# Low parts of key and receptance weights on VectorE, and four output blocks advanced together behind the recurrence

## What was changed

It does two things. For the key and receptance blocks GpSimd makes only the high parts; VectorE subtracts the low parts, in a new order among its mixing, scan and key passes, and ScalarE's key passes are spread over more steps. Behind the recurrence, output blocks 2 and 3 get buffers of their own (`pH`, `pL`) as blocks 0 and 1 had, and all four advance with each tile of y; their raw weights are loaded ahead of the second load of X, VectorE makes the low parts of blocks 0, 1 and 4, and GpSimd those of 2, 3 and 5. The gates use more PSUM banks and are made before the first tile of y, and all eight output blocks have a bank each.

```diff
     oL = at("oL", [P, 2, DT, P], zone(5, 8192), F32R)
+    pH = at("pH", [P, 2, DT, P], zone(9), F32R)
+    pL = at("pL", [P, 2, DT, P], zone(9, 8192), F32R)
     YH = at("YH", full, zone(1), F32R)
...
             APART[START["rwkv_o"] + e] = oH[:, e, :, :], oL[:, e, :, :]
+            APART[START["rwkv_o"] + 2 + e] = pH[:, e, :, :], pL[:, e, :, :]
         FREED = {2: 1, 4: 2, 5: 3, 6: 5, 7: 5}
...
             pre = START["rwkv_o"] // RAW
-            with sp.Fori(1, pre) as i:
+            with sp.Fori(1, pre + 1) as i:
                 rest(0, RAW, i)
...
             sp.dma_start(X[:, :, :], xT).then_inc(S("x_again"), 16)
-            with sp.Fori(pre, NBLK // RAW) as i:
+            with sp.Fori(pre + 1, NBLK // RAW) as i:
                 rest(0, RAW, i)
...
                     pool.wait_ge(S("blk"), b - (SPL - 1))
-                elif b - START["rwkv_o"] in (0, 1):
+                elif b - START["rwkv_o"] in range(4):
                     pool.wait_ge(S("rec_done"), 1)
-                elif b - START["rwkv_o"] in (2, 3):
-                    pool.wait_ge(S("blk"), START["rwkv_o"])
                 elif b in FREED:
...
+            def lo_apart(b, j):
+
+                hi, lo = APART[b]
+                pool.tensor_tensor(lo, raw[:, j, :].rearrange("p (k m) -> p k m", k=DT), hi.bitcast(F32), ALU.subtract)\
+                    .then_inc(S("split_ready"), 1)
+
             def split_lo(j, a, z, b=None):
...
                 if isinstance(b, int) and b in APART:
-                    hi, lo = APART[b]
-                    pool.tensor_tensor(lo, raw[:, j, :].rearrange("p (k m) -> p k m", k=DT), hi.bitcast(F32), ALU.subtract)\
-                        .then_inc(S("split_ready"), 1)
+                    lo_apart(b, j)
                 else:
...
-            for b in range(2 * RAW):
+            for b in range(START["k"]):
                 split(b, b % RAW, b // RAW)
-            splits(2 * RAW, START["gate_up"])
+            for b in range(START["k"], START["v"]):
+                split_hi(b, b % RAW, b // RAW)
+            pool.wait_ge(S("split_ready"), START["v"])
+            splits(START["v"], START["gate_up"])
             for n in range(QT):
...
             splits(START["gate_up"], START["rwkv_o"])
-            for b in range(START["rwkv_o"], START["rwkv_o"] + RAW):
-                split(b, b % RAW, b // RAW)
-            splits(START["rwkv_o"] + RAW, START["kv_v"] + 4)
+            y0 = START["rwkv_o"]
+            for b in range(y0, y0 + 4):
+                split_hi(b, b % RAW, b // RAW)
+            pool.wait_ge(S("split_ready"), y0 + 2)
+            lo_apart(y0 + 2, 2)
+            lo_apart(y0 + 3, 3)
+            for b in range(y0 + 4, y0 + 6):
+                split_hi(b, b % RAW, b // RAW)
+            pool.wait_ge(S("split_ready"), y0 + 5)
+            split_lo(1, 0, DT, y0 + 5).then_inc(S("split_ready"), 1)
+            splits(y0 + 6, START["kv_v"] + 4)
...
-            GATE_BANKS = [6, 7, 4]
+            GATE_BANKS = [6, 7, 4, 0, 1, 2, 3, 6]
             g0, y0 = START["gate_up"], START["rwkv_o"]
...
                     pe.wait_ge(S("sg_split"), 1)
-                if e >= 3:
-                    pe.wait_ge(S("gn_aff"), e - 2)
-                acc = ps[:, GATE_BANKS[e % 3], :]
+                if e == 3:
+                    pe.wait_ge(S("gn_c"), DT)
+                if e == 7:
+                    pe.wait_ge(S("gn_aff"), 1)
+                acc = ps[:, GATE_BANKS[e], :]
                 mm = three(acc, (g0 % SPL, e), sgH[:, 0, :], sgL[:, 0, :], True, False)
...
                 acc = ps[:, e, :]
-                pe.matmul(acc, oH[:, e, k, :], YH[:, k, :], start=k == 0, stop=False)
-                pe.matmul(acc, oH[:, e, k, :], YL[:, k, :], start=False, stop=False)
-                mm = pe.matmul(acc, oL[:, e, k, :], YH[:, k, :], start=False, stop=k == DT - 1)
+                wH, wL = APART[y0 + e]
+                pe.matmul(acc, wH[:, k, :], YH[:, k, :], start=k == 0, stop=False)
+                pe.matmul(acc, wH[:, k, :], YL[:, k, :], start=False, stop=False)
+                mm = pe.matmul(acc, wL[:, k, :], YH[:, k, :], start=False, stop=k == DT - 1)
                 if k == DT - 1:
...
-            SPREADS = [2, 3, 5]
+            SPREADS = [5, 4, 7]
             for e in range(5):
                 gate_tile(e)
-            pe.wait_ge(S("gn_c"), DT)
+            pe.wait_ge(S("gn_aff"), 3)
             for i in range(3):
                 spread("gn", i, SPREADS, gnR)
+            for e in range(5, DT):
+                gate_tile(e)
             for k in range(DT):
-                if k + 5 < DT:
-                    gate_tile(k + 5)
                 if k + 3 < DT:
...
                 if k == 0:
-                    ready(y0 + 1)
+                    ready(y0 + 3)
+                    pe.wait_ge(S("gn_aff"), 7)
                 pe.wait_ge(S("y_lo"), k + 1)
-                for e in range(2):
+                for e in range(4):
                     y_apart(e, k)
             pe.wait_ge(*count("gn_used", DT))
-            for e in range(2, DT):
+            for e in range(4, DT):
                 ready(y0 + e)
-                if e >= 4:
-                    pe.wait_ge(S("x_up"), e - 3)
                 for k in range(DT):
-                    mm = three(ps[:, e % 4, :], ((y0 + e) % SPL, k), YH[:, k, :], YL[:, k, :], k == 0, k == DT - 1)
+                    mm = three(ps[:, e, :], ((y0 + e) % SPL, k), YH[:, k, :], YL[:, k, :], k == 0, k == DT - 1)
                 mm.then_inc(S("blk"), 1)
...
+            def key_gained(i):
+                mark(act.activation(KN[:, i, :], Kk[:, i, :], ACT.Copy, scale=vcol("k_k", i)), "kk_raw")
+
+            def key_factor(i):
+                if i >= 2:
+                    act.wait_ge(S("k_scaled"), i - 1)
+                mark(act.activation(kfac[:, i % 2, :], AG[:, i, :], ACT.Identity, scale=vcol("k_a", i), bias=oka[:, i:i + 1]), "k_factor")
+
             mix_prev(0)
...
                     mark(act.activation(sgF[:, :, :], sgF[:, :, :], ACT.Sigmoid), "sg_ready")
-                if 4 <= n < 8:
-                    e = 2 * (n - 4)
+                if n in (4, 5, 7, 9):
+                    e = 2 * (4, 5, 7, 9).index(n)
                     act.wait_ge(*count("scan", e + 2))
...
                     mark(act.activation(DEC[:, e:e + 2, :], DEC[:, e:e + 2, :], ACT.Exp, scale=DECAY), "decay")
-                if n == 9:
+                if n == 10:
                     rkv_read(0)
-                if n == 11:
                     act.wait_ge(S("rkv_read"), 8)
-                    for i in range(DT):
-                        mark(act.activation(KN[:, i, :], Kk[:, i, :], ACT.Copy, scale=vcol("k_k", i)), "kk_raw")
-                if 12 <= n < 20:
-                    i = n - 12
-                    if i >= 2:
-                        act.wait_ge(S("k_scaled"), i - 1)
-                    mark(act.activation(kfac[:, i % 2, :], AG[:, i, :], ACT.Identity, scale=vcol("k_a", i), bias=oka[:, i:i + 1]), "k_factor")
                 if n > 1:
                     mix_hi(n)
+                if n >= 11 and n % 2:
+                    key_gained((n - 11) // 2)
+                if n >= 12 and n % 2 == 0:
+                    key_factor((n - 12) // 2)
+            key_gained(7)
+            key_factor(6)
+            key_factor(7)
             rkv_read(1)
...
                     act.wait_ge(S("blk"), START["gate_up"] + 2)
-                mark(act.activation(G[:, e, :], ps[:, (6, 7, 4)[e % 3], :], ACT.Copy), "gn_aff")
-
-            for e in range(5):
+                mark(act.activation(G[:, e, :], ps[:, (6, 7, 4, 0, 1, 2, 3, 6)[e], :], ACT.Copy), "gn_aff")
+
+            for e in range(6):
                 gate_read(e)
             for i in range(DT):
-                if i + 5 < DT:
-                    gate_read(i + 5)
                 act.wait_ge(S("y_gated"), i + 1)
                 mark(act.activation(YH[:, i, :], tmp[i % 2][:, :], ACT.Copy), "y_hi")
+                if i == 0:
+                    gate_read(6)
+                    gate_read(7)
             norm_squares(1, "m0", "mlp_g", 0, HH)
...
+            def low_part(b):
+
+                j, s = b % RAW, b % SPL
+                dve.wait_ge(S("hi_ready"), b + 1)
+                dve.tensor_tensor(wlo[:, s, :, :], raw[:, j, :].rearrange("p (k m) -> p k m", k=DT),
+                                  whi[:, s, :, :].bitcast(F32), ALU.subtract).then_inc(S("split_ready"), 1)
+
             def gate_lora_a():
...
                 link(dve.tensor_tensor(loS[0:32, 2, :], ps[32:64, 5, :], rstd[32:64, :], ALU.mult), "g_read")
+                low_part(START["k"])
                 link(dve.tensor_tensor(sgF[:, 0, 1:T], sgF[:, 0, 1:T], loS[:, 1, 0:T - 1], ALU.add))
...
             gate_lora_b()
-            for n in range(NMIX):
-                if 0 < n and n + 1 < NMIX:
-                    mix(n + 1)
-                if n > 1:
-                    mix_lo(n)
-                if n == 1:
```

(66 more changed lines are left out.)

## The program it belongs to

```python
def rwkv7_time_mix(h, mu, w_rkv, w0, w1, w2, a0, a1, a2, g1, g2,
                   k_k, k_a, r_k, lnx_w, lnx_b, w_o):
    x_prev = jnp.pad(h[:, :-1], ((0, 0), (1, 0), (0, 0)))
    xx = x_prev - h
    xs = h[None] + xx[None] * mu[:, None, None, :]
    x_r, x_w, x_k, x_v, x_a, x_g = xs[0], xs[1], xs[2], xs[3], xs[4], xs[5]
    rkv = jnp.einsum('pbtd,pde->pbte', jnp.stack([x_r, x_k, x_v]), w_rkv)
    r, k, v = rkv[0], rkv[1], rkv[2]
    g = jax.nn.sigmoid(x_g @ g1) @ g2
    k = k * (1.0 + (a - 1.0) * k_a)
...
    _, y = lax.scan(step, S0, (tm(r_h), tm(w_h), tm(k_h), tm(v_h), tm(kk), tm(b_h)))
...
    y = (y - mean) * lax.rsqrt(var + GN_EPS)
    y = y.reshape(B, T, D) * lnx_w.astype(f32) + lnx_b.astype(f32)
    y = (y + bonus.reshape(B, T, D)).astype(h.dtype) * g
    return y @ w_o
```

## The kernel as it stood

| | |
|---|---|
| median of 3 runs | 2429.76 us (2427.02 to 2432.6) |
| profiled execution | 2427.87 us, span 2426.0 us |
| TensorE (PE) busy | 2339.6 us, 96% |
| VectorE (DVE) busy | 1190.7 us, 49% |
| GpSimd (POOL) busy | 1293.8 us, 53% |
| ScalarE (ACT) busy | 576.1 us, 24% |
| chain that ended last | PE 87%, DVE 8%, issue 2%, ACT 2% |

### Its profile

One profiled execution on the slowest core, in us unless ns is written; L12 is line 12 of the kernel. 1 busy time (PEld: TensorE's weight loads), 2 busy tenths in 40 slices (PEclk: granted clock), 3 DMA queues, 4 the chain that ended last, 5 costly groups with the idle time before them and its releaser, 6 DMA issues.

```text
span 2426.0 us, 41845 instructions
## 1 busy us (share of the span) xinstructions
PE 2339.6 (96%) x16922; PEld 1878.7 (77%) x16922; DVE 1190.7 (49%) x1469; ACT 576.1 (24%) x1176; POOL 1293.8 (53%) x839
## 2 busy tenths in 40 slices
PE   8989999899999999999999999999999999999999
PEld 5767888578888877677788888787877777888887
DVE  7887333673433362566533343527045657633333
ACT  4542433221101031244211010101015531201100
POOL 5652001256666655565566666566645535666665
PEclk9999999899999999999999999999999999999999
DMA  4220000223322222110222223223221112232222
GB/s 152 81 74 22 3 3 3 105 70 100 100 96 95 95 78 87 61 36 28 87 96 96 95 95 97 92 97 122 96 78 53 36 36 77 92 100 97 95 95 87
DMA packets 50447, 188.37 MB, mean 78 GB/s; under 512 B 5616, under 2 KB 5744, under 8 KB 49808
## 3 DMA queue, kind: packets, MB, share of 16 engines
q1 hardware_dynamic: 49824, 183.40, 22.7%
q10 hardware_dynamic: 496, 3.12, 0.3%
HBM read 184.33 MB, written 2.10 MB: 77 GB/s over the span
## 4 chain that ended last, share of the span: by engine, by line
PE 87%; DVE 8%; issue 2%; ACT 2%; POOL 1%; DMA 0%; ACTq 0%; DVEq 0%; SPq 0%; POOLq 0%
PE ps L623 23%; PE ps L624 23%; PE ps L625 23%; PE ps L1168 2%; PE ps L1183 2%; PE ps L813 2%; PE ps L635 2%; DVE HL L2061 1%; PE ps L1149 1%; PE ps L1150 1%; PE ps L823 1%; PE ps L821 1%; PE ps L806 1%; DVE ssq L1845 1%; PE ps L799 1%
## 5 line engine op out<-in xcount | busy, mean ns | idle before, releaser
L461 POOL TENSOR_TENSOR wlo<-raw,whi 128x1024 fp32r<-128x1024 f32 (+1 forms) x352 | 821.7, 2334 | 26.2
L454 POOL TENSOR_SCALAR whi<-raw 128x1024 fp32r<-128x1024 f32 x333 | 363.1, 1090 | 735.4 <-PE ps L625 724.1
L623 PE MATMUL ps<-HH,whi 128*128 128x512 f32 x1312 | 528.6, 403 | 8.7 <-DVE HL L2061 8.7
L625 PE MATMUL ps<-HH,wlo 128*128 128x512 f32 x1312 | 513.7, 392 | 0.0
L624 PE MATMUL ps<-HL,whi 128*128 128x512 f32 x1312 | 513.5, 391 | 0.0
L623 PEld LDWEIGHTS ps<-HH,whi 128*128 128x128 f32 x1312 | 247.8, 189 | 70.3 <-DVE HL L2061 14.7
L623 PE MATMUL ps<-hidH,whi 128*128 128x512 f32 x768 | 298.8, 389 | 0.0
L624 PE MATMUL ps<-hidL,whi 128*128 128x512 f32 x768 | 298.8, 389 | 0.0
L625 PE MATMUL ps<-hidH,wlo 128*128 128x512 f32 x768 | 298.8, 389 | 0.0
L625 PEld LDWEIGHTS ps<-HH,wlo 128*128 128x128 f32 x1312 | 247.8, 189 | 52.6
L624 PEld LDWEIGHTS ps<-HL,whi 128*128 128x128 f32 x1312 | 248.1, 189 | 51.9 <-issue 4.1
(11 more groups left out here) (457 smaller groups left out, 3591.9 us busy)
## 6 DMA issues: line engine op xcount, KB each, us to landing
raw<-stream SPq DMA_DIRECT2D x336, 512.0 KB, 3.3
X<-xT SPq DMA_DIRECT2D x2, 1024.0 KB, 6.6
X<-xT SPq DMA_DIRECT2D x1, 2048.0 KB, 7.9
CW<-cmpw ACTq DMA_DIRECT2D x1, 2048.0 KB, 9.0
out<-X SPq DMA_DIRECT2D x4, 512.0 KB, 2.7
cst<-consts SPq DMA_DIRECT2D x1, 511.5 KB, 9.4
c2f<-consts ACTq DMA_DIRECT2D x1, 466.0 KB, 3.1
c2s<-consts ACTq DMA_DIRECT2D x1, 466.0 KB, 4.0
```

The source lines that it names most:

```text
L454: pool.tensor_scalar(hi, raw[:, j, :].rearrange("p (k m) -> p k m", k=DT), 1.0, 0.0, ALU.mult, ALU.add)\
L461: return pool.tensor_tensor(wlo[:, s, a:z, :], raw[:, j, a * P:z * P].rearrange("p (k m) -> p k m", k=z - a), whi[:, s, a:z, :].bitcast(F3 ...
L623: pe.matmul(acc, whi[:, s, k, :], hi, start=start, stop=False)
L625: return pe.matmul(acc, wlo[:, s, k, :], hi, start=False, stop=stop)
```

## Timing with the edit

The kernel now needs 1.1% less time.

The changed kernel takes 2401.49 us (2398.84 to 2403.52, 4 runs) against 2429.23 us for four runs of the kernel before beside it: a ratio of 0.9886, 95% interval 0.9871 to 0.9902, which is 24 to 31 us less. The profiled spans are 2398.9 and 2426.0 us.

The account below looks back on a forecast made before the run. The prediction took TensorE as the longest chain, but starved, in both touched stretches. Gains of 5 us in keys and receptances and 12 us behind the recurrence gave 2412.5 us, range 2403 to 2424.

Parts of the forecast that it names:

- TensorE was starved in both stretches: Keys and receptances, and behind the recurrence: TensorE is the longest chain but waits, 8.9 us for mixL and 10.2 for YL.
- most of VectorE's added work would be paid by faster neighbours: Keys and receptances: sixteen low parts add perhaps 22 us to VectorE, mostly repaid by faster passes beside them; gain 5 us.
- four blocks per tile would fill TensorE: Behind the recurrence: 12 matmuls, 2.7 us, per y tile match VectorE's pace; TensorE ends 16 us earlier, net gain 12 us.
- The new wait for the fifth output block: Output blocks: the fifth block's high part must wait for the third to finish, a new wait of some 2.5 us.
- VectorE's residual chain: Output blocks: 24 residual operations start only near 485 us, form the chain and end near 516 instead of 528.

## Looking back

### Why the range was missed: a gain in two places, one sized too small and one for another reason

The forecast was 2412.5 us, between 2403 and 2424; the kernel takes 2401.49, a gain of 27.7 us where 17 were expected. The main cause of the gain is that GpSimd's subtractions no longer run beside VectorE's chains, together with an order of work (passes interleaved, gates made ahead of the y tiles) in which VectorE and ScalarE wait less: 12.2 us through keys and receptances, where 5 were forecast, and some 9 to 10 of the 12.1 us behind the recurrence, where 12 were forecast for another reason. Four output blocks side by side add only 2 to 4 us. The last 3 us are no part of the change.

- **That TensorE was starved in both stretches** was right. It waited 8.9 us for mixL, the low part of a mixed input tile, and 10.2 us for YL, that of a y tile, before (2.0 of the 10.2 us lie ahead of the window from 460 to 490 us to which the prediction gave them all); both waits are gone, and its granted clock rose from 0.93 to 1.00 (115 to 162 us) and from 0.77 to 1.00 (the y tiles). The clock fell behind some of such waits: in the kernel before, a wait for mixL ended at 123.7 us, and from 124.5 us matmuls step 0.43 us apart instead of 0.23 for 3 us.
- **That most of VectorE's added work would be paid by faster neighbours, for 5 us in all,** is the step that failed: the term was mis-sized, and the stretch gave 12.2 us. The added work was priced about right, 20.4 us for the sixteen low parts against 22, but the neighbours gave back more than all of it. Fourteen low parts lie in the stretch of keys and receptances and cost VectorE 17.2 us there, and yet its busy time fell from 86.28 to 71.65 us. In the same order with the low parts on GpSimd it was 85.19 us, so the other passes gave back some 31 us, about 2 for each of the fifteen subtractions that GpSimd then made there. With sixteen pairs of idle subtractions put beside VectorE again, its busy time rose by 34 us and the stretch from 91.25 to 112.0 us. The mean of 1295 ns for VectorE's mixing passes (mixM) hid this: they do not run at half speed, but sixteen of the 24 took 0.72 to 0.75 us and five 2.8 to 2.9. Also, the prediction counted what could be regained in 47 us only, 115 to 162 us; the whole stretch, 103.5 us, was 16 us longer than TensorE's own pace. The timelines of the kernel before show one of the long passes, first GpSimd's, then VectorE's:

```profile
100.53 2.72 POOL L461 TENSOR_TENSOR wlo<-raw,whi 128x1024 fp32r<-128x1024 f32 x1
```

```profile
101.02 2.78 DVE L1912 SCALAR_TENSOR_TENSOR mixM<-H,omu,mixT 128x512 f32<-128x512 f32 x1
```

 VectorE's pass, 0.75 us when alone, ends 0.55 us behind GpSimd's. The Trainium skill ("SBUF — State Buffer", section "SBUF: two separate sides") describes this as a port pair that the two engines share, held by one of them for a whole instruction when VectorE has two inputs in SBUF and GpSimd reads there, while the other blocks. The traces agree: 2.78 us beside the subtraction against 0.75 alone.
- **The new order of VectorE's and ScalarE's passes was given nothing in the sum.** Alone, with the subtractions still on GpSimd, it takes TensorE's waits for mixL from 8.9 to 2.2 us and gains 8.2 us (95.24 instead of 103.48); the move alone, in the old order, gains 8.4 (95.10). VectorE's chain, work plus waits for ScalarE, was what TensorE followed, and either remedy brings it near TensorE's own pace, sixteen blocks of 5.46 us or 87.4; the second then has only 4 us left to win.
- **That four blocks per tile would fill TensorE, and that this made the gain behind the recurrence,** was wrong; that the 12 us forecast and the 12.1 measured are alike is luck. The forecast had TensorE end 16 us earlier and VectorE take back 4; TensorE ended 12.1 us earlier and VectorE took nothing back. With two blocks per tile and all else of the change, the stretch from the first gate to the MLP is 65.33 us, against 63.28 with four and 75.38 before. What the prediction read as too little work per tile was a chain that came late: the last gates stood between the tiles (put back, they cost 5.7 us), and GpSimd's subtractions ran beside VectorE (four put back cost 3.3 us). Both were put back one at a time and with two blocks per tile; together they make 9 of the 10 us.
- **The new wait for the fifth output block** was right, 2.07 us for a forecast of 2.5. In this profile it also brought seven matmuls at the lower clock, 0.43 us apart, which is 1.2 GHz against 2.4 by the granted clock, and cost some 1.6 us more. In three variants of the kernel with the same code from the gates on the wait was as long, no slow matmul followed, and the stretch took 61.6 to 61.7 us: there four blocks are worth 3.7 us.
- **That VectorE's residual chain (adding each output block to X, splitting the next input, summing squares) would hold TensorE back and eat 4 us** was wrong. It was priced from a window in which GpSimd's subtractions lay beside it. With four blocks there at once VectorE ran several operations while GpSimd stood still, and two of its sums of squares took 0.68 instead of 2.88 us. From the changed kernel's timeline:

```profile
481.02 0.68 DVE L2117 TENSOR_TENSOR X<-X,ps 128x512 f32<-128x512 f32 x1
481.62 0.74 DVE L2110 SCALAR_TENSOR_TENSOR HL<-X,vec,HH 128x512 fp32r<-128x512 f32 x1
482.28 0.68 DVE L1871 TENSOR_TENSOR ssq<-ssq,tmpA 128x512 f32<-128x512 f32 x1
...
484.34 2.88 DVE L1871 TENSOR_TENSOR ssq<-ssq,tmpB 128x512 f32<-128x512 f32 x1
```

 The last of these is beside a subtraction of GpSimd again (483.96, 2.71 us). VectorE had caught up by the sixth block, and TensorE's end moved by the same 24 us as the start of the MLP.
- **The remaining 3 us** of the difference lie in stretches that the change does not touch, where one execution had a higher granted clock than the other: from the MLP on the same code took 1900.1 to 1904.8 us in eight profiles. No forecast could hold them, and the interval of 24 to 31 us is consistent with none of them belonging to the change.

### What to carry to other kernels

Where a two-input pass of VectorE shows a mean well above its shortest, look in the timeline for GpSimd's passes beside it: a subtraction moved from GpSimd to VectorE can shorten VectorE's own chain (1.22 us added, 2.1 us saved here). Two remedies for one chain do not add up once the chain meets the next engine's pace; try each alone before crediting both. When an engine waits for tiles that come late, ask what stands between the tiles on the engines that make them, before giving it more work per tile.

### What the runs showed that was not expected

- GpSimd's one-input high parts hinder VectorE far less than its subtractions: in the changed kernel they still run through the whole stretch, sixteen of about 1.2 us, and mixM has a mean of 814 ns, against 1295 with the subtractions there. They are not free: two mixM passes beside high parts took 1.53 and 1.60 us instead of 0.75.
- Two shorter GpSimd passes hinder about as much as one long one: through keys and receptances a pair of idle subtractions cost VectorE 2.1 us, a low part about 2. With idle subtractions beside the y tiles, four GpSimd passes of 512 columns took 6.71 us in all, and three of VectorE's passes beside them 1.6 to 1.8 us instead of 0.69, 3.3 us over the four:

```profile
453.49 1.66 DVE L2219 TENSOR_TENSOR tmpB<-KR,G 128x512 f32<-128x512 f32 x1
455.07 0.73 DVE L2207 SCALAR_TENSOR_TENSOR KR<-KR,vec,ps 128x512 f32<-128x512 f32 x1
455.85 0.98 DVE L2211 TENSOR_TENSOR YL<-tmpB,YH 128x512 fp32r<-128x512 f32 x1
456.75 1.76 DVE L2215 TENSOR_TENSOR KR<-KR,BON 128x512 f32<-128x512 f32 x1
458.55 1.64 DVE L2219 TENSOR_TENSOR tmpA<-KR,G 128x512 f32<-128x512 f32 x1
```

 The pass of 0.73 us among them reads PSUM (ps), only one tile in SBUF and one number per partition (vec), and is not held up. The Trainium skill ("SBUF — State Buffer", section "Who interferes with whom") says that a VectorE instruction with at most one SBUF input, outside the modes that use two ports, does not contend with GpSimd; this row agrees, 0.73 us beside GpSimd's passes.
- The same wait of 2.07 us was followed by seven matmuls at the lower clock in one profile and by none in three others, so a short wait's price varied between 2.1 and 3.7 us.
